# Attention: where the inverse sums enter the turned probabilities

### What does this kernel compute?

```python
scale = HEAD_DIM ** -0.5
logits = jnp.concatenate([
    jnp.einsum('bqkgd,bskd->bkgqs', q, k_lat),
    jnp.einsum('bqkgd,bskd->bkgqs', q, k_ctx)], axis=-1).astype(jnp.float32) * scale
p = jax.nn.softmax(logits, axis=-1).astype(v_lat.dtype)
return (jnp.einsum('bkgqs,bskd->bqkgd', p[..., :s], v_lat)
        + jnp.einsum('bkgqs,bskd->bqkgd', p[..., s:], v_ctx))
```

### Which lines change?

A buffer `inverse` of three 128x128 tiles is added. VectorE no longer multiplies the exponentials; it multiplies the rows of a 128x128 identity by the inverse sums, which gives a diagonal matrix. TensorE multiplies each of the four blocks of exponentials by that matrix with an ordinary fp32 matmul, in place of the transpose. The waits and semaphores are the same.

```diff
+    inverse = place("inverse", [P, 3, P], F32, shared + 39424)
@@ VectorE
                 step(nc.vector.reciprocal(nmax[:, m, 3:4], nmax[:, m, 2:3]))
-                nc.vector.tensor_scalar(prob[:, m % 3, :], prob[:, m % 3, :], nmax[:, m, 3:4], None, ALU.mult).then_inc(prob_ready, 1)
+                nc.vector.tensor_scalar(inverse[:, m % 3, :], ident[:, :], nmax[:, m, 3:4], None, ALU.mult).then_inc(prob_ready, 1)
@@ TensorE
                 for st in range(4):
-                    ins = nc.tensor.transpose(ps[:, turned_bank(m), st * P:(st + 1) * P], prob[:, m % 3, st * P:(st + 1) * P], ident[:, :])
+                    ins = mm(ps[:, turned_bank(m), st * P:(st + 1) * P], prob[:, m % 3, st * P:(st + 1) * P], inverse[:, m % 3, :],
+                             start=True, stop=True)
                 ins.then_inc(probT_ready, 1)
```

### What does the profiler show before the change?

How to read it: one execution, slowest core, us unless ns; L and a number is a source line. 1 busy time by engine, 2 the same in 40 slices (tenths; PEclk the granted TensorE clock), 3 DMA queues, 4 the chain that set the end, 5 groups by cost and what they waited for, 6 DMA issues and landing times.

```text
span 2003.6 us, 24992 instructions
## 1 busy us (share of the span) xinstructions
PE 1965.9 (98%) x10188; PEld 1609.5 (80%) x10188; DVE 1391.5 (69%) x1424; ACT 969.3 (48%) x1265; POOL 110.9 (6%) x196
## 2 busy tenths in 40 slices
PE   6999989999999999999999999999999999999998
PEld 4677756778888888888888888788888888888886
DVE  3666998889867787788888675766666455555556
ACT  6432565455544455544444464555554454444444
POOL 1111001000000000000000000000000000000000
PEclk9999999999999999999999999999999999999999
DMA  9998768779989899799999626577776566555653
GB/s 359 338 378 319 277 257 297 272 252 323 353 293 348 313 360 364 262 367 363 355 395 383 219 85 193 175 252 253 257 251 220 187 192 210 189 192 198 218 190 126
DMA packets 152261, 542.80 MB, mean 271 GB/s; under 512 B 9393, under 2 KB 10577, under 8 KB 114641
## 3 DMA queue, kind: packets, MB, share of 16 engines
q1 hardware_dynamic: 119312, 335.77, 47.9%
q0 software_dynamic: 31744, 201.34, 27.1%
q10 hardware_dynamic: 1090, 4.09, 0.5%
HBM read 535.91 MB, written 2.10 MB: 269 GB/s over the span
## 4 chain that ended last, share of the span: by engine, by line
PE 94%; DVE 3%; ACT 1%; DMA 1%; issue 1%; POOL 0%; ACTq 0%; DVEq 0%; POOLq 0%
PE ps L2098 13%; PE ps L2036 12%; PE ps L2032 12%; PE ps L2035 11%; PE ps L2096 11%; PE ps L2099 6%; PE ps L1848 6%; PE ps L2095 6%; PE ps L1849 5%; PE ps L1850 5%; PE ps L2257 1%; PE ps L1913 1%; PE ps L2204 1%; DMA spare<-in_ada_w 1%; PE ps L2242 1%
## 5 line engine op out<-in xcount | busy, mean ns | idle before, releaser
L1201 DVE TENSOR_TENSOR w_lo<-raw,w_hi 128x1024 fp32r<-128x1024 f32 x616 | 749.5, 1223 | 467.9 <-ACT w_hi L727 467.6
L727 ACT ACTIVATE w_hi<-raw 128x1024 fp32r<-128x1024 f32 x616 | 649.4, 1059 | 845.7 <-PE ps L2036 345.8
L2098 PE MATMUL ps<-hh,w_hi 128*128 128x512 f32 x1088 | 427.5, 398 | 1.1 <-DVE hh L1627 1.1
L2032 PE MATMUL ps<-w_hi,hh 128*128 128x512 f32 x992 | 385.9, 389 | 0.0
L2036 PE MATMUL ps<-w_hi,hh 128*128 128x512 f32 x992 | 385.9, 389 | 0.0
L2035 PE MATMUL ps<-w_lo,hh 128*128 128x512 f32 x992 | 385.9, 389 | 0.0
L2096 PE MATMUL ps<-hh,w_hi 128*128 128x512 f32 x960 | 379.9, 396 | 0.0
L2099 PE MATMUL ps<-hh,w_lo 128*128 128x256 f32 x1088 | 302.9, 278 | 0.0
L2095 PE MATMUL ps<-hh,w_lo 128*128 128x256 f32 x960 | 267.5, 279 | 0.0
L2099 PEld LDWEIGHTS ps<-hh,w_lo 128*128 128x128 f32 x1088 | 205.7, 189 | 40.9
L2035 PEld LDWEIGHTS ps<-w_lo,hh 128*128 128x128 f32 x992 | 186.2, 188 | 38.9
(11 more groups left out here) (252 smaller groups left out, 1620.4 us busy)
## 6 DMA issues: line engine op xcount, KB each, us to landing
raw<-in_mlp_w SPq DMA_DIRECT2D x256, 1024.0 KB, 5.3
ada_raw<-in_ada_w POOLq DMA_DIRECT2D x151, 1024.0 KB, 6.2
spare<-in_ada_w POOLq DMA_DIRECT2D x29, 1024.0 KB, 6.6
raw<-in_attn_w_qkv SPq DMA_DIRECT2D x24, 1024.0 KB, 10.1
raw<-in_attn_w_o SPq DMA_DIRECT2D x16, 1024.0 KB, 5.7
raw<-in_fourier_w_o SPq DMA_DIRECT2D x16, 1024.0 KB, 5.1
g_row<-in_ada_w POOLq DMA_DIRECT2D x12, 1024.0 KB, 9.0
g_row<-gate_rows SPq DMA_DIRECT2D x48, 64.0 KB, 5.2
```

What stands on the lines that cost most here:

```text
L727: act.activation(w_slot(s)[0], raw[:, piece % RAW, s % 2, :], ACT.Copy).then_inc(hi_ready, 1)
L1201: nc.vector.tensor_tensor(lo, raw[:, s // 2 % RAW, s % 2, :], hi.bitcast(F32), ALU.subtract).then_inc(lo_ready, 1)
L2032: ins = mm(bank_of(tt, nb), h_hi[:, k % KT, tok], hi[:, cols], start=start, stop=False)
L2098: mm(both, w_hi[:, s % SPLIT, w], hh[:, k, :, :], start=(k == 0), stop=False, skip_group_check=True)
```

### How long did it take before?

| | |
|---|---|
| measured, median of 3 | 2003.79 us |
| profiled execution, own time | 2005.52 us |
| span of the profiled execution | 2003.6 us |
| TensorE (PE) busy over the span | 1965.9 us, 98% |
| VectorE (DVE) busy | 1391.5 us, 69% |
| ScalarE (ACT) busy | 969.3 us, 48% |
| stretch 255 to 375 us: PE / DVE / ACT busy | 113.44 / 105.31 / 69.31 us |
| 265 to 275 us: PE / DVE busy | 7.49 / 9.75 us |
| 275 to 285 us: PE / DVE busy | 8.40 / 9.65 us |
| matmul records of L2242 (the turns), 255 to 375 us | 128, mean 279 ns |
| granted TensorE clock, 255 to 375 us | 1.00 of full |

### What was predicted before the run?

The prediction took TensorE to bound the attention stage; 14.4 us of added passes less 3 us taken back gave about +11.5 us, so 2015.3 us, range 2010 to 2021.

### Did it help?

Change in run time: +0.56%.

The changed kernel takes 2016.27 us (median of 4 runs, 2015.41 to 2016.41) against 2004.53 us for the kernel before (4 runs): 11.7 us more, ratio 1.0056, 95% interval 1.0044 to 1.0069. The two profiled executions differ by 10.0 us in span (2003.6 and 2013.6 us).

A forecast was written before the change was run, and what follows sets the result against it.

The forecast's parts named there:

- Which engine sets the pace: Attention stage, about 255 to 375 us: TensorE sets the pace almost everywhere, busy 113.4 of 120 us.
- The price of a unit: TensorE's four turns: one-pass transposes become two-pass fp32 products, 0.41 to 0.64 us more; 0.45 us taken, 14.4 us over 32.
- upper price: TensorE's turns: if weight loads set the pace, eight take 1.09 us, so a unit grows by 0.64 us.
- What is given back: Where TensorE waits for VectorE, mainly 265 to 285 us with 4.1 us idle: 3 us taken back.
- two ways that the forecast named: At 265 to 285 us, some seven units hide extra passes in idle time or gain up to 0.25 us each.
- VectorE's saving: VectorE's multiplication falls from 486 ns to about 0.24 us, saving 0.25 us a unit, 8 us in all, mostly off the path.
- Nothing recovered later: After the attention stage TensorE is above 90% busy until the end, so a delay is not recovered.
- The other side: TensorE's 128-column fp32 product costs no more than the transpose, 0.11 us; about 2001 us; faster by over 0.2% had chance 0.03.
- the sum of 11.5 us: Whole kernel: 14.4 us for TensorE's added passes less 3 us taken back, about +11.5 us.

### Why was the prediction right?

The main cause of the outcome: four one-pass transposes a unit became four fp32 products of two passes each, on the engine that sets the pace. TensorE's half of the change alone (the exponentials scaled by VectorE as before, but turned by fp32 products with the plain identity) took 2016.16 us against 2005.83 us (ratio 1.0054); the whole change had 1.0056.

- **Which engine sets the pace.** The forecast took TensorE as the limit, busy 113.4 of 120 us. It was: from the first exponentials to the last value product TensorE's busy time grew by 13.6 us and the stage by 10.0 us, although VectorE was relieved of 5.5 us of work in the same stretch.
- **The price of a unit.** The forecast read a transpose as one pass (one matmul record in the trace) and a true fp32 product as two, took 0.108 us for a pass over 128 columns from the passes over 256 and 512, and came to 0.45 us more for each of 32 units, 14.4 us. Turn by turn the chain shows that price: 0.44 us became 0.89 us, or 0.59 us became 1.09 us. TensorE's busy time grew by 13.6 us, a little under the value taken. The 0.45 us a unit that the forecast put on the transposes was low, since it shared 14.5 us among 32 units and only 28 of them are on that chain (0.52 us each); the difference that it used did not rest on this. Its upper price, 0.64 us, came from a row of eight weight loads 1.09 us long; on the chain the same eight pairs of load and product take 0.79 us, so that bound was too high. With the same products in fp32r, one record each, a turn cost 0.39 or 0.59 us and the kernel 2005.20 us against 2005.83 us, so it is the second pass that costs, and not the diagonal operand, the extra buffer or a true product as such. The Trainium skill, "FP8 and Floating Point Precision", section "TensorE Precision Notes", counts four passes through the array for a true fp32 product. The traces show two records for it; in time they agree at 512 columns, where a score product takes 0.86 us on the chain and an fp32r product of the same size 0.23 us. For the turns, at 128 columns, the ratio was only 2.3 (0.89 against 0.39 us for four products).
- **What is given back.** The forecast took 3 us back from the time in which TensorE waits for VectorE, mainly from 265 to 285 us; TensorE's idle time fell from 6.56 to 2.98 us, 3.6 us. The amount was near, the place was not: of the 4.1 us idle from 265 to 285 us, 2.5 us were one wait for ScalarE's copy of the turned probabilities, which stayed in every kernel measured, and only 1.6 us were given back there. The other 2 us came later, mostly at 295 to 305 and 365 to 375 us, where TensorE had idled 1.1 and 1.2 us. Of the two ways that the forecast named, passes hidden in idle time and VectorE's shorter step, the first is enough: with TensorE's half alone, and VectorE at its old 486 ns, the idle time still fell to 3.2 us and the kernel took 2016.16 us.
- **VectorE's saving** was mis-sized. The straight line from 160 ns for one element to 486 ns for 512 gave 0.24 us for 128 elements, a saving of 0.25 us a unit and 8 us in all; the step measured 287 ns, a saving of 0.20 us and 6.4 us in all. In the full change it moved nothing that shows. Alone it does a little: with VectorE's half alone (the identity scaled, the turns left as transposes, the inverse sums thus left out of the output) TensorE's idle time in the stage fell by 2.1 us, and with the fp32r products, as cheap as the transposes, the stage was 2.0 us shorter; yet the whole kernels took 2004.91 and 2005.20 us against 2005.83 us, and intervals of 0.9983 to 1.0000 and 0.9991 to 1.0009 leave open how much of that reaches the end.
- **Nothing recovered later.** The forecast said so because TensorE is above 90% busy from the stage to the end (in the last fortieth of the page it is between 80 and 90%). The part behind the stage took 1629.2 us before and 1628.2 us after, and 1627.8 to 1629.8 us in the other kernels measured, so at most about 1 us could have been recovered. Eight further passes a unit cost 27.6 us more by the medians, with idle time at 2.7 us: a delay of TensorE here reaches the end in full.
- **The other side**, a product no dearer than the transpose, did not come with fp32 operands (0.89 us against 0.44 us a turn). It did come with fp32r ones, and even then no gain was measured: ratio 1.0000 (0.9991 to 1.0009).

That the sum of 11.5 us lies 0.2 us from the 11.7 us of the medians is in part luck. In the profiled pair the passes cost 13.6 us and not 14.4, and 3.6 us and not 3 were given back; both errors go the same way, and the stage grew by 10.0 us. The medians lie 1.7 us above that, and their interval spans about 9 to 14 us, so the runs bear out the mechanism and its size but not its last microsecond.

### What carries over to other kernels?

Count the records per instruction in the trace before moving work onto TensorE: a product that stands in for a transpose in fp32 brought a second pass here, 10.0 us in the stage, and the 6.4 us saved on VectorE, which wasn't the limit, didn't pay for it. Price added TensorE work by the step from one instruction to the next on the chain, and not by the length of a record; and before dividing a share of the chain by a count, check that all of them are on the chain. The first few microseconds of such an addition may vanish into idle time that another engine causes, so measure what is idle in the stage, and for whom it waits; beyond it, the charge is full. Two changes that fill the same idle time can't both be paid for it.

### What did the runs show of the hardware?

A record of a turn is about 275 ns long whether it is a transpose, an fp32 pass or an fp32r product, and in a run of them the engine steps from one to the next in 0.10 to 0.11 us. The Trainium skill, "TensorE: Matmul & The Clock Gate", section "PE-mode transpose", has about 275 ns for a 128x128 bf16 transpose in one kernel's context, and the fp32 transposes here have a median of 273 ns; taken as the price of one, this would be 2.5 times too much.

Small products did not become cheaper with fewer columns or fewer bits. In the kernel before, eight pairs of a weight load and a product of four columns took 0.79 us on the chain, 0.10 us each, and the fp32r turns of 128 columns took as much, 0.39 us for four, though an fp32r product of 512 columns takes 0.23 us and a quarter of that would be 0.06 us. By the section "LDWEIGHTS (loading the stationary operand)" of that page of the Trainium skill a load of 128 columns is an estimate of 128/1.2 = 107 ns, and the rows come near it, at 0.10 to 0.11 us. So in these short one-pass products the load probably sets the step; this was not tested by itself.

The granted clock fell once in the profiled stage of three of the kernels run: VectorE's half alone, TensorE's half alone, and the products made twice. With VectorE's half alone, soon after 2.5 us in which TensorE was idle, it was 0.50 of full from 274 to 276 us, the level of 1.2 GHz, and 0.79 on the average of 270 to 278 us. The eight passes of one value product took 3.10 us where they otherwise take 1.73 us, and the score product behind them 1.18 us in place of 0.86 us: 1.7 us in all, and the same excess stands in the other two. The kernel before, the changed one and the one with fp32r products have an idle time of the same length at this place and kept a clock of 1.00. What decides it stays open; a difference of 1 to 2 us between two profiled stages can come from it alone.

```profile
272.38 0.63 PE ps L2243 x4
273.00 3.10 PE ps L2258 x8
276.10 1.18 PE ps L2205 x2
```
